# Experts, row norm and gated embedding of a two-layer trunk in one stage

## The diff under test

The norm stage behind the experts and the stage of the gated embedding are taken out. Their work goes to a new class `PleTail`, whose lists are appended to those of `stage_experts` behind the loop of further blocks, in the same block and with the same buffers (the seven raw buffers, the split buffers, `xg`, `yo`, `exp_xT`, PSUM `px`, `ph`, `py`). The final norm of the second layer is part of it.

- The norm is folded: the gain multiplies the rows of `w_gate` while these are split, and 1/rms is the `scale` of the sigmoid. TensorE transposes and multiplies h as it is.
- `p` is loaded while the last expert pieces are still split (`load_ahead`); `w_proj` and the four pieces of `w_gate` when the last split is done; the rows of `pair_rows` when the last scatter has landed, into three buffers. GpSimd has no part in the combination any more: VectorE makes two passes for each tile.
- `p w_proj` is three passes of split operands now, all eight tiles before the first gate product, and ScalarE keeps the results in SBUF.
- Gate products are eight steps of a whole tile (48 matmuls). Sigmoid, product and sum work on 1024 columns.

The core of the diff:

```diff
+    def load_ahead(self, sp):
+        sp.dma_start(self.gcol[:], self.gain.rearrange("o (p k) -> p (o k)", p=P)).then_inc(self.gcol_in, 16)
+        sp.wait_ge(self.exp_w_lo_set, N_USES)
+        sp.dma_start(self.pn, self.p_l.rearrange("(t p) d -> p t d", p=P)).then_inc(self.p_in, 16)
+    def sync(self, sp, count):
+        sp.wait_ge(self.exp_w_lo_set, count * PIECES + (N_USES + AHEAD))
...
+        sp.wait_ge(self.exp_y_out[0], count * 16 + 16 * NE // 2)
+        sp.wait_ge(self.exp_y_out[1], 16 * NE // 2)
+        for t in range(NT):
+            if t >= 3:
+                sp.wait_ge(self.h_ready, t - 2)
+            sp.dma_start(self.y[t % 3], self.y_d[2 * P * t:2 * P * (t + 1), :].rearrange("(p c) d -> p c d", c=2)).then_inc(self.y_in[t % 3], 16)
...
+    def tensor(self, pe, count):
+        for t in range(NT):
+            project(t)
+            if t == 5:
+                turn(0)
+        turn(1)
+        for t in range(NT):
+            gate(t)
+            if t + 2 < NT:
+                turn(t + 2)
...
+    def scalar(self, act):
+        for t in range(NT):
+            if t < 4:
+                split_gate(t)
+            keep_projected(t)
+            if t >= 2:
+                square(t - 2)
+            if t == 5:
+                keep_h(0)
+        square(NT - 2)
+        square(NT - 1)
+        act.wait_ge(self.inv_ready, 1)
+        nc.scalar.activation(self.rstd[:], self.inv[:], ACT.Sqrt).then_inc(self.rstd_ready, 1)
+        act.wait_ge(self.rstd_ready, 1)
+        keep_h(1)
+        for t in range(NT):
+            gate(t)
+            if t + 2 < NT:
+                keep_h(t + 2)
+            if self.final is not None and t:
+                final_square(t - 1)
+                final_root(t - 1)
...
+    def vector(self, dve):
+        for i in range(3):
+            combine(i)
+            split_gate(i)
+        combine(3)
+        split_h(0)
+        split_gate(3)
+        for t in range(4, NT):
+            combine(t)
+        dve.wait_ge(self.squares, NT)
...
+        split_h(1)
...
-            ple = PleWeights(core, f"ple{i}", a["p"][i, 0], a["ple_w_gate"][i], a["ple_w_proj"][i])
-                stage_norm(core, f"pn{i}", row(a["ple_norm"][i]), parts=(x_hi, x_lo), y_d=y_d, ahead=(ple.load,))
-                stage_ple(core, f"pe{i}", (x_hi, x_lo), ple, (row(a["final_norm"]), out[0]) if i == 1 else None)
```

More of the change, by code:

```diff
@@ L671, in _ @@
                 add(NJ - 1)
[L674 to L702, removed]
@@ L1173, in stage_experts @@
+def stage_experts(core, name, xn_d, y_d, weights, slots, more, inputs, final=None):
     nc = core.nc
@@ L1181, in stage_experts @@
         xT_hi, xT_lo = (sb(n, [P, KD, P], F32R) for n in ("xT_hi", "xT_lo"))
-        si, gg = sb("si", [P, FE]), sb("gg", [P, FE])
-        gT_hi, gT_lo = (sb(n, [P, KF, P], F32R) for n in ("gT_hi", "gT_lo"))
+        silu_out = sb("silu_out", [P, 2, FE])
+        si, gg = silu_out[:, 0], silu_out[:, 1]
+        small = sb("small", [P, 4, FE], F32R)
+        gT_hi, gT_lo = (small[:, i].rearrange("p (k n) -> p k n", n=P) for i in range(2))
         yo = sb("yo", [P, 2, D])
@@ L1254, in for_further @@
                             step(g * MORE_GROUP + i)
+            return count
+        tail = PleTail(core, name, sb, sem, inputs, final, y_d, raw, w_hi, w_lo, xg, yo, (xT_hi, xT_lo), small, silu_out, px, ph, py)
+        tail.given(w_lo_set, x_turned, xT_lo_set, y_out, y_ready)
         with nc.Block() as block:
@@ L1269, in _ @@
                     more_load(0, e, q)
+                tail.load_ahead(sp)
                 def more_step(j):
@@ L1277, in more_step @@
                         more_load(j + 1, e, q)
-                for_further(sp, more_step)
+                tail.sync(sp, for_further(sp, more_step))
             @block.gpsimd
@@ L1380, in more_step @@
                         products2(q, SPLIT_OF[q]).then_inc(w_used, 1)
[L1382 removed]
+                tail.tensor(pe, for_further(pe, more_step))
             @block.scalar
@@ L1452, in _ @@
                 for_further(act, more_step)
+                tail.scalar(act)
             @block.vector
@@ L1506, in _ @@
                 for_further(dve, more_step)
+                tail.vector(dve)
 PICK = TOPK // P
@@ L2207, in build @@
                     stage_route(core, f"route{i}", router, cmat_d, slots, more, experts.load_first)
-                stage_experts(core, f"exp{i}", xn_d, y_d, experts, slots, more)
-            ple = PleWeights(core, f"ple{i}", a["p"][i, 0], a["ple_w_gate"][i], a["ple_w_proj"][i])
-            with ple.ctx, nc.sbuf_tensor(f"ple{i}_hi", [P, KD, S], F32R) as x_hi, nc.sbuf_tensor(f"ple{i}_lo", [P, KD, S], F32R) as x_lo:
-                stage_norm(core, f"pn{i}", row(a["ple_norm"][i]), parts=(x_hi, x_lo), y_d=y_d, ahead=(ple.load,))
-                stage_ple(core, f"pe{i}", (x_hi, x_lo), ple, (row(a["final_norm"]), out[0]) if i == 1 else None)
+                stage_experts(core, f"exp{i}", xn_d, y_d, experts, slots, more,
+                              (a["p"][i, 0], a["ple_w_gate"][i], a["ple_w_proj"][i], row(a["ple_norm"][i])), (row(a["final_norm"]), out[0]) if i == 1 else None)
 def attention(core, a, cmat_d, row):
```

342 lines of the change are left out of this document (190 added, 152 removed).

## The program it belongs to

```python
def rmsnorm(x, g):
    y = xf * lax.rsqrt(jnp.mean(xf * xf, axis=-1, keepdims=True) + EPS)
    return (y * g.astype(jnp.float32)).astype(x.dtype)
...
        h = h + hier_moe(rmsnorm(h, ffn_norm[i]), ...)
        gate = jax.nn.sigmoid(rmsnorm(h, ple_norm[i]) @ ple_w_gate[i])
        h = h + gate * (p[i] @ ple_w_proj[i])
    return rmsnorm(h, final_norm)
```

## Baseline

| | us |
|---|---|
| median of 3 runs | 3057.96 (3055.05 to 3059.39) |
| the profiled execution | 3059.77 |
| its span in the trace | 3057.6 |
| TensorE busy | 2701.3 (88%) |
| VectorE busy | 1904.0 (62%) |
| ScalarE busy | 1528.5 (50%) |
| GpSimd busy | 227.8 (7%) |

### One profiled run, no edit

How to read it: one execution, slowest core, us unless ns; L and a number is a source line. 1 busy time by engine, 2 the same in 40 slices (tenths; PEclk the granted TensorE clock), 3 DMA queues, 4 the chain that set the end, 5 groups by cost and what they waited for, 6 DMA issues and landing times. The chain is left out here.

```text
span 3057.6 us, 31648 instructions
## 1 busy us (share of the span) xinstructions
PE 2701.3 (88%) x11840; PEld 2071.1 (68%) x11842; DVE 1904.0 (62%) x2629; ACT 1528.5 (50%) x1769; POOL 227.8 (7%) x174
## 2 busy tenths in 40 slices
PE   6999989965999999955989996898939999999388
PEld 5888867854888888844745443455738888888366
DVE  3112144347998898846144888754368899889543
ACT  4221111025778788735034554554237887877433
POOL 0000000001111111012000000100011111111200
PEclk8999989987999999976989998999969999999689
DMA  3222252136999999934011000001159999999511
GB/s 139 103 104 78 78 202 95 62 144 241 387 388 389 375 385 378 344 130 157 0 40 56 1 28 7 3 1 55 51 214 356 374 384 384 386 387 381 188 53 55
DMA packets 136710, 579.67 MB, mean 190 GB/s; under 512 B 28656, under 2 KB 40816, under 8 KB 82928
## 3 DMA queue, kind: packets, MB, share of 16 engines
q1 hardware_dynamic: 117264, 544.06, 46.6%
q0 software_dynamic: 19296, 33.60, 2.9%
HBM read 550.32 MB, written 63.96 MB: 201 GB/s over the span
## 5 line engine op out<-in xcount | busy, mean ns | idle before, releaser
L1245 DVE TENSOR_TENSOR exp_w_lo<-experts_raw,exp_w_hi 128x2048 fp32r<-128x2048 f32 x400 | 909.3, 2289 | 147.9 <-ACT exp_w_hi L1242 145.3
L1242 ACT CAST exp_w_hi<-experts_raw 128x2048 fp32r<-128x2048 f32 x400 | 762.3, 1913 | 185.8 <-PE exp_ph L355 89.4
L353 PE MATMUL exp_ph<-exp_w_hi,exp_xT_hi 128*128 128x512 f32 x1056 | 420.6, 398 | 5.7 <-DVE exp_xT_lo L1233 5.5
L355 PE MATMUL exp_ph<-exp_w_hi,exp_xT_lo 128*128 128x512 f32 x1056 | 414.6, 393 | 0.0
L354 PE MATMUL exp_ph<-exp_w_lo,exp_xT_hi 128*128 128x512 f32 x1056 | 413.8, 392 | 0.0
L1636 PE MATMUL proj_pp<-at_in_chunks,at_xT 128*128 128x512 f32 (+1 forms) x640 | 241.5, 531 | 1.9 <-PEq L105 1.9
L353 PEld LDWEIGHTS exp_ph<-exp_w_hi,exp_xT_hi 128*128 128x128 f32 x1056 | 200.9, 190 | 47.2 <-DVE exp_xT_lo L1233 6.7
L355 PEld LDWEIGHTS exp_ph<-exp_w_hi,exp_xT_lo 128*128 128x128 f32 x1056 | 199.9, 189 | 43.0
L354 PEld LDWEIGHTS exp_ph<-exp_w_lo,exp_xT_hi 128*128 128x128 f32 x1056 | 200.3, 190 | 39.8
L353 PE MATMUL exp_py<-exp_w_hi,exp_gT_hi 128*128 128x512 f32 x528 | 212.8, 403 | 8.6 <-DVE exp_gT_lo L1239 8.6
L355 PE MATMUL exp_py<-exp_w_hi,exp_gT_lo 128*128 128x512 f32 x528 | 208.6, 395 | 0.0
(11 more groups left out here) (314 smaller groups left out, 4635.5 us busy)
## 6 DMA issues: line engine op xcount, KB each, us to landing
experts_raw<-in_moe_w SPq DMA_DIRECT2D x400, 1024.0 KB, 7.5
gm_in_chunks<-in_a_w_in SPq DMA_DIRECT2D x8, 2048.0 KB, 8.1
gmlp_rows<-gin_act_out SPq DMA_DIRECT2D x64, 256.0 KB, 2.0
pn_y<-pair_rows SPq DMA_DIRECT2D x16, 1024.0 KB, 6.2
gout_v<-gmlp_rows SPq DMA_DIRECT2D x16, 512.0 KB, 5.0
gout_u<-gmlp_rows SPq DMA_DIRECT2D x16, 512.0 KB, 3.9
gout_raw<-in_a_w_out SPq DMA_DIRECT2D x16, 512.0 KB, 8.4
xn_rows<-ffn_xn SPq DMA_DIRECT2D x16, 512.0 KB, 2.6
```

The lines of the kernel that those rows point to most:

```text
L353: nc.tensor.matmul(out, x[0], w[0], start=first, stop=False)
L355: return nc.tensor.matmul(out, x[1], w[0], start=False, stop=last)
L1242: return nc.scalar.copy(w_hi[:, slot], raw[:, source])
L1245: return nc.vector.tensor_tensor(w_lo[:, slot], raw[:, source], w_hi[:, slot].bitcast(F32), ALU.subtract)
```

## Measured

The kernel now needs 3.4% less time.

The changed kernel takes 2953.20 us (median of 4 runs, 2952.36 to 2954.11), beside 3056.51 for the kernel before: a ratio of 0.966, with a 95% interval of 0.964 to 0.968. That is 103 us less. The forecast was 2959.0, with a range of 2943 to 2983. The profiled execution took 2952.76 us, with a span of 2950.9 and a mean granted clock of 0.952.

The account below looks back on a forecast made before the run. Norm stage: engines waiting for each other; gate stage: TensorE. Terms: 3059.8 - 50.3 - 51.7 (layers) + 2.2 + 0.8 (ends) = 2960.8 profiled, 1.8 above the runs' median: 2959 us, range 2943 to 2983.

Parts of the forecast that it names:

- everything a little earlier: Rival, both layers: scatter at its fast end, no low clock at product 1; 6 us in each layer, 2947; chance 0.09.
- The interval as the thing to count: Each layer, last expert matmul to last gate product: 193.0 and 192.4 us before; anything taken off is time won.
- When the first row tile lands: Behind the experts' end: 16.7 us in the first layer (weights bind), 14.7 in the second (scatter taken at 8.3).
- The projection costs nothing: Three passes, 21.9 us a layer, costed at nothing, standing while rows of `pair_rows` are awaited and combined.
- From there to the second product: From first row landing: gate product 0 at t = 22, TensorE idle from 33 or 35.5 to 38.5.
- The low clock at the second product: Gate product 1, after TensorE's idleness: 14 matmuls at 0.43 us before the first at 0.23, costing 2.8 us.
- A turn between products: Eight transposes of h for each tile between gate products, 1.17 us in a row; tiles of 12.1 us.
- The ends: Behind TensorE's end: 3.7 us in the first layer (2.2 more), 6.5 in the second (0.8 more).
- The earlier load of p: Ahead of four loads of the first layer's first further block; counted as nothing, 0 to 3 us allowed.
- the low clock at the start of the second layer's projections: Rival: all 96 projection matmuls run at 1.2 GHz, 8 us in each layer, 2975 us; chance 0.18.
- The one with ScalarE holding the projections back: Rival: projections wait until the combinations are over, 21.9 us on the path in each layer, 3003; chance 0.08.
- The clock in the gate products: Rival, slower than before: low clock through gate products, 76 us a layer, 2975 + 152 = 3127; chance 0.03.

Follow-up runs that it names:

- The single pass: Changed kernel with one pass of p w_proj in place of three (4 matmuls a row tile instead of 12): 2948.95 us, ratio 0.965.
- the halved projection of before: Kernel before with one of the two projection matmuls of each step left out in the last layer alone: 3044.98 us, ratio 0.9955.
- the kernel with two blocks: Changed kernel with its whole tail, load of p included, in a block of its own behind the experts' block: 2986.19 us, ratio 0.977.

## Afterwards

### Why the prediction was right

The time was in the range, 6 us below the forecast, and the mechanism of the likeliest case was the one that came. By the time alone it can't be told from the last rival, "everything a little earlier" at 2947, which lies 6 us to the other side; the steps tell them apart, as the scatter did not land at its fast end. Step by step:

- **The interval as the thing to count.** Right: the two intervals gave 54.5 and 55.1 us, 109.6 together, and the ends and the rest took back 2.9 of them. They are 138.5 and 137.3 us long, below the 141 to 143 that the prediction named as its sign; the two over-sized terms below are the reason.
- **When the first row tile lands.** 16.9 and 14.6 us behind the experts' end, for 16.7 and 14.7. The scatter took 7.7 and 8.4 us for the assumed 8.3. In the first layer the weights came last, as predicted: they were issued 3 us later than assumed (1353.86), and the experts ended 3 us later too. In the second the scatter did. That 8.3 held is in part luck: it was a median taken over from the expert loads, and with fewer weights ahead the same scatter takes less. The Trainium skill, page "DMA: Bandwidth & Descriptors", section "Queues, rings and completion order", has a DMA engine take turns between its queues packet by packet, and I had drawn from it, as the other reading, a landing near 3.2 us. The trace does not bear out that landing: 7.7 and 8.4 us with 5 MB of weights issued ahead, 3.4 to 4.9 with 2 MB. How the engines share their time between the two queues no run here shows.
- **The projection costs nothing.** Right. It ran from 2810.0 to 2834.9, beside the splits of w_gate and the combinations. The single pass gained 0.3 and 0.4 us in the tails; the halved projection of before gained 0.87 us for each step.
- **From there to the second product.** In the second layer, counted from the first combination, the first gate product started at 21.7 us (forecast 22), the last combination ended at 33.1 (33.2), the low part of the second tile at 38.1 (38.5), and TensorE waited until then. The new wait stood where the prediction put it, 3.8 and 5.4 us for 3.0 to 5.5.
- **The low clock at the second product.** Over-sized: 2.8 us were taken, from 14 slow matmuls. There were 4 in the first layer (1411.6 to 1413.4) and 10 in the second (2856.5 to 2860.8), which cost 0.9 and 2.0 us.
- **A turn between products.** Over-sized: 12.1 us a tile were taken, with 1.17 for the eight transposes; it is 11.79, so a turn adds 0.83. Over six tiles that is 2 us. With the clock this makes TensorE's end 121.7 and 122.8 us behind the first rows in place of 126, which is nearly all that the intervals are shorter than forecast.
- **The ends.** 3.7 us in the first layer, as forecast; in the second the last scale starts 6.0 us behind TensorE (2945.45 - 2939.43) for 6.5.
- **The earlier load of p.** 0 to 3 us were allowed. The first further block started 0.5 us late by its scatter; the 3 us by which the first layer's experts ended later are not shown to be p's: the kernel with two blocks, which has no load of p there, ended them another 1.2 us later.

Of the rivals, the low clock at the start of the second layer's projections lasted for six matmuls only (2810.0 to 2812.7), after which each took 0.23 us. The Trainium skill, page "TensorE: Matmul & The Clock Gate", section "Part 1: The HAM clock gate (the "warmup" mystery)", says that activity releases the clock, and the trace agrees here. The one with ScalarE holding the projections back would have made them start behind the combinations; the last of them ended 14.9 us before the last combination did (2834.9 and 2849.8). The clock in the gate products stayed at 0.97.

Taken apart, a layer's 55 us come out as follows, each from its own experiment: 27.5 (estimated, twice the measured half) for the projection off the path, 16.5 for the single block, 8 to 10 for copies that need not wait for the norm, 4 to 5 for combinations on VectorE. The sum, 56 to 59, is near 55, though some were taken from the kernel before and some from the changed one, and they needn't add up: the transposes of h, for one, now stand between the products at 0.83 us a tile, which no experiment prices.

### What to carry to other kernels

Where one stage ends in a chain of waits and the next is bound by one engine, look for that engine's work that depends on nothing in the chain and put it there; half of this gain was that, and the proof is that shortening it no longer helps. A new single stage leaves the waits that its own order makes: ask of each tile's copies what they are queued behind, since two copies moved ahead of four combinations made the two tails another 13.7 us shorter. When an experiment changes values that later steer control flow (routing, here), compare the counts of instructions before the times, or change only the last layer.

### What I had not expected of the hardware

- A scatter from GpSimd's queue lands later the more SyncE has issued ahead of it: 7.7 to 8.4 us with 5 MB of weights, 3.4 to 4.9 with 2 MB, 2.5 to 2.7 with at most 1 MB.
- GpSimd's drain at the end of a block takes 5.4 to 5.7 us in the kernel before and in the changed one, but what a block's end costs is what stands in a row with it: 16.5 us in each layer here.
- In the middle of the expert blocks a wait of 1.84 us was followed in some profiles by a clock of 0.83 over the next ten microseconds and in others by 1.00, with the same code and order up to there.
